# Mixer weights in float32 on 32-column parts of the array, a longer ring, and bias rows spread on the chip

**Trace summary.** How to read it: one execution, slowest core, us unless ns; L and a number is a source line. 1 busy time by engine, 2 the same in 40 slices (tenths; PEclk the granted TensorE clock), 3 DMA queues, 4 the chain that set the end, 5 groups by cost and what they waited for, 6 DMA issues and landing times.

```text
span 774.5 us, 7838 instructions; the slowest of 8 cores (766.4 to 774.5 us)
## 1 busy us (share of the span) xinstructions
PE 702.2 (91%) x3168; PEld 370.7 (48%) x3168; DVE 351.0 (45%) x440; ACT 273.6 (35%) x369; POOL 35.6 (5%) x31
## 2 busy tenths in 40 slices
PE   4998999898999889999999999999997879798865
PEld 3887866565553346555543334344342323332333
DVE  5675296978699998899921101101001010101101
ACT  5654476678871439866701101101001010101101
POOL 0220200600000000000000000000000000010000
PEclk9999999999999999999999999999999999999998
DMA  8999269999899999999999999999999999999995
GB/s 259 285 343 325 108 203 309 347 350 367 286 341 334 342 347 318 336 339 342 347 331 339 348 342 341 335 342 343 344 331 329 348 342 348 337 320 352 344 339 174
DMA packets 36583, 248.97 MB, mean 321 GB/s; under 512 B 4308, under 2 KB 5662, under 8 KB 6942
## 3 DMA queue, kind: packets, MB, share of 16 engines
q1 hardware_dynamic: 35008, 244.34, 92.7%
q10 hardware_dynamic: 1540, 4.13, 2.1%
HBM read 247.93 MB, written 0.52 MB: 321 GB/s over the span
## 4 chain that ended last, share of the span: by engine, by line
PE 44%; DVE 19%; DMA 18%; issue 14%; ACT 4%; POOL 0%; POOLq 0%; DVEq 0%; SPq 0%; ACTq 0%
DMA w_raw<-w_up_dram 13%; PE bank L1473 11%; DVE w_low L1096 10%; PE bank L1482 5%; PE bank L1464 4%; PE bank L1465 4%; PE bank L1466 4%; PE bank L1497 4%; PE bank L1498 3%; PE bank L1722 3%; PE bank L1499 3%; DMA g_fin<-g_final_dram 3%; DVE conv_prod L1190 2%; DVE c_near L1192 2%; ACT w_high L756 2%
## 5 line engine op out<-in xcount | busy, mean ns | idle before, releaser
L1096 DVE TENSOR_TENSOR w_low<-w_raw,w_high 128x2048 fp32r<-128x2048 f32 x86 | 194.9, 2286 | 41.9 <-ACT w_high L756 41.2
L756 ACT ACTIVATE w_high<-w_raw 128x2048 fp32r<-128x2048 f32 x86 | 163.0, 1911 | 47.9 <-PE bank L1466 31.6
L1473 PE MATMUL bank<-w_raw,h_plain 128*66 128x512 f32 x352 | 154.0, 593 | 5.7 <-DMA w_raw<-w_up_dram 5.7
L1399 DVE TENSOR_SCALAR f_sum<-f_near,par 128x64 f32<-128x64 f32 x44 | 10.8, 310 | 213.3 <-ACT f_near L1034 213.3
L1722 PE MATMUL bank<-w_raw,f_u 128*64 128x256 f32 x704 | 83.7, 383 | 23.3 <-DMA w_raw<-w_down_dram 23.3
L1473 PEld LDWEIGHTS bank<-w_raw,h_plain 128*66 128x66 f32 x352 | 47.3, 138 | 105.4 <-issue 101.6
L1482 PE MATMUL bank<-w_raw,h_plain 128*64 128x512 f32 x352 | 81.7, 600 | 8.5 <-DMA w_raw<-w_up_dram 8.4
L1464 PE MATMUL bank<-w_high,loc_high 128*66 128x512 f32 (+1 forms) x192 | 78.6, 409 | 8.3 <-DVE w_low L1096 8.3
L1024 ACT ACTIVATE f_gate<-bank,gate_scale 66x512 f32<-66x512 f32 x11 | 7.5, 683 | 217.5 <-PE bank L1473 217.5
L1722 PEld LDWEIGHTS bank<-w_raw,f_u 128*64 128x64 f32 x704 | 48.9, 137 | 57.6 <-DMA w_raw<-w_down_dram 22.9
L1465 PE MATMUL bank<-w_low,loc_high 128*66 128x512 f32 (+1 forms) x192 | 76.2, 397 | 0.0
(11 more groups left out here) (178 smaller groups left out, 656.5 us busy)
## 6 DMA issues: line engine op xcount, KB each, us to landing
w_raw<-w_up_dram SPq DMA_DIRECT2D x88, 1024.0 KB, 32.8
w_raw<-w_in_dram SPq DMA_DIRECT2D x63, 1024.0 KB, 15.5
w_raw<-w_down_dram SPq DMA_DIRECT2D x43, 1024.0 KB, 33.2
w_raw<-w_out_dram SPq DMA_DIRECT2D x16, 1024.0 KB, 9.5
w_raw<-w_attn_o_dram SPq DMA_DIRECT2D x8, 1024.0 KB, 13.8
w_raw<-w_conv_o_dram SPq DMA_DIRECT2D x8, 1024.0 KB, 7.6
kv_x<-xt_all_dram SPq DMA_DIRECT2D x3, 1024.0 KB, 13.9
gates<-b_in_dram ACTq DMA_DIRECT2D x2, 528.0 KB
```

The source lines that it names most:

```text
L756: act.activation(high, w_raw[s][:, :], ACT.Copy).then_inc(high_split, 1)
L1096: dve.tensor_tensor(low[:, :], raw[:, :], high, ALU.subtract).then_inc(low_split, 1)
L1473: ins = pe.matmul(ps, tokens[:, k0 + kk, :], w_raw[RING_SLOT[c]][:, block_cols(kk)], start=first and kk == 0, stop=last and kk == KQ - 1)
```

**Starting point.**

| what | value |
|---|---|
| median time of 3 runs | 776.71 us |
| the profiled execution's own time; its span | 776.25 us; 774.5 us |
| k and v chunks end, mixer matmuls begin | 105.4 us |
| last matmul of `w_out` in three parts | 379.9 us |
| TensorE, VectorE, ScalarE, GpSimd busy | 702.2, 351.0, 273.6, 35.6 us |
| moved by DMA | 248.97 MB, mean 321 GB/s |

**Computes.**

```python
h = rmsnorm(x, norm_mix_g)                       # x: 512 x 2048 float32
z = h @ w_in + b_in                              # q 1024 | k 512 | v 512 | GLU 2048 | gates 4096
q = rope(rmsnorm(q)); k = rope(rmsnorm(k))
a = block_attention(q, k, v) @ w_attn_o
c = u * sigmoid(ug)                              # u, ug: the halves of GLU
c = silu(layernorm(depthwise_conv(c, 31 taps))) @ w_conv_o
g_a, g_c = split(sigmoid(gates))
x = x + (g_a * a + g_c * c) @ w_out
h2 = rmsnorm(x, norm_ffn_g)
gt, val = split(h2 @ w_ffn_up)                   # 2048 x 11264
x = x + (silu(dwconv3(gt)) * val) @ w_ffn_down   # 5632 x 2048
y = rmsnorm(x, norm_final_g)
```

**Change tried.** All mixer chunks behind k and v are float32 without a split: the tokens of a block are cut into parts of 32, 32 and the rest (2 or 32), each on 32 columns of the array, so that a chunk is 12 matmuls in three waves of four. The sums of a group lie in four quarters of two banks; ScalarE copies the two parts that lie elsewhere to `spare`, and VectorE adds them with one more operation. The split stays for the k and v chunks, with 2 high buffers in place of 4; the ring has 12 slots in place of 10, the last v chunk and one more chunk have slots of their own, and the two high buffers take chunks once k and v are done. The last x load stands behind chunk index 12 and not 11. Each bias row is loaded to one partition and spread by GpSimd. The places of the small steps between chunks are set anew.

```diff
+N_HIGH = 2
+N_RING = 12
 PIECED = (0, 1, LAST_C)
 
 LOADS = {0: 2, LAST_C: KQ}
 X_LOADS = 2
 
-
...
-XT_LOAD_AFTER = {1: 1, 7: 2, 11: 3}
+XT_LOAD_AFTER = {1: 1, 7: 2, 12: 3}
...
+QUARTER = P // 4
+MAIN, SIDE = 0, 1
+WAVES = ((0, 0, MAIN, 0), (0, 1, MAIN, 1), (3, 0, SIDE, 2), (3, 1, SIDE, 3),
+         (1, 0, MAIN, 0), (1, 1, MAIN, 1), (0, 2, MAIN, 2), (2, 2, MAIN, 3),
+         (2, 0, MAIN, 0), (2, 1, MAIN, 1), (1, 2, MAIN, 2), (3, 2, MAIN, 3))
+WAVE_FIRST = ((0, 0), (0, 1), (3, 0), (3, 1), (0, 2), (2, 2))
+WAVE_LAST = ((2, 0), (2, 1), (3, 0), (3, 1), (1, 2), (3, 2))
...
@@ -224,24 +250,24 @@
 def plan_slots():
 
     return ([(-1, N_CHUNKS)] * N_RING
-            + [(-1, 12), (-1, 15)]
+            + [(-1, 14), (-1, 15)]
             + [(36, N_CHUNKS)]
-            + [(16, 32)]
-            + [(24, 78)]
-            + [(71, N_CHUNKS - 14)]
+            + [(19, 78)]
+            + [(61, N_CHUNKS - 14)]
             + [(V_END - 1, N_CHUNKS)] * 2
             + [(V_END - 1, 41)]
             + [(36, N_CHUNKS)]
             + [(42, N_CHUNKS)] * 2
             + [(OUT_C - 1, G_FIN_C - 1)]
-            + [(FFN_C - 1, N_CHUNKS)] * N_HIGH)
+            + [(V_END - 1, N_CHUNKS)] * N_HIGH
+            + [(V_END - 1, V_END - 1)]
+            + [(V_END - 2, TURN_C_AT[0] - 1)])
 
 
 ATT_SLOT = N_RING
 X_SLOT = ATT_SLOT + 1
 GLU_SLOT = X_SLOT + 1
-EARLY_SLOT = GLU_SLOT + 1
-BIAS_SLOT = EARLY_SLOT + 1
+BIAS_SLOT = GLU_SLOT + 1
...
@@ -587,13 +610,10 @@
                     sp.wait_ge(chunk_used, RING_BEFORE[c] + 1)
                 elif s == GLU_SLOT:
                     sp.wait_ge(c_turned, 2)
-                elif s == EARLY_SLOT:
-                    sp.wait_ge(kt_stored, KV_HEADS)
                 elif s == BIAS_SLOT:
                     sp.wait_ge(q_turned, 2)
                 elif s == NEAR_SLOT:
-                    sp.wait_ge(chunk_used, PLAIN_END)
-                    sp.wait_ge(c_low_ready, 2)
+                    sp.wait_ge(c_ready, 2)
                 elif KV_SLOT <= s < KT_SLOT:
                     sp.wait_ge(chunk_used, V_END)
                 elif s == KT_SLOT:
@@ -602,8 +622,10 @@
                     sp.wait_ge(o_summed, KV_HEADS)
                 elif s == K_SLOT:
                     sp.wait_ge(chunk_used, OUT_C)
-                elif s >= HIGH_SLOT:
-                    sp.wait_ge(chunk_used, FFN_C)
+                elif HIGH_SLOT <= s < LAST_V_SLOT:
+                    sp.wait_ge(chunk_used, V_END)
+                elif s == SQUARES_SLOT:
+                    sp.wait_ge(x_totalled, 1)
                 if c in PIECED:
                     loads = LOADS.get(c, 1)
...
+            pool.wait_ge(bqk_loaded, 16)
+            pool.partition_broadcast(b_qk[:, :], b_qk[0:1, :], channels=P).then_inc(bqk_spread, 1)
             pool.wait_ge(meansq_ready, 1)
...
+            pool.wait_ge(bglu_loaded, 16)
+            pool.partition_broadcast(glu[0:LOC, :, :].rearrange("p two n -> p (two n)"),
+                                     glu[0:1, :, :].rearrange("p two n -> p (two n)"),
+                                     channels=LOC).then_inc(bglu_spread, 1)
...
+            def fold_out(g):
+
+                act.wait_ge(chunk_used, group_end(g))
+                rest = group_rows(g) - OWN
+                act.activation(spare[g % 2][0:OWN, :], bank[2 + g % 2][OWN:P, :], ACT.Copy).then_inc(folded, 1)
+                act.activation(spare[g % 2][OWN:OWN + rest, :], bank[g % 2][3 * QUARTER:3 * QUARTER + rest, :],
+                               ACT.Copy).then_inc(folded, 1)
...
+            def add_up(g, out, bias):
+
+                rows = group_rows(g)
+                rstd = x_rstd[0:rows, TT:TT + 1]
+                dve.wait_ge(chunk_used, group_end(g))
+                step(dve.scalar_tensor_tensor(out=out, in0=bank[g % 2][0:rows, :], scalar=rstd, in1=bias,
+                                              op0=ALU.mult, op1=ALU.add))
+                dve.wait_ge(folded, 2 * g + 2)
+                return dve.scalar_tensor_tensor(out=out, in0=spare[g % 2][0:rows, :], scalar=rstd, in1=out,
+                                                op0=ALU.mult, op1=ALU.add)
+
             def glu_evacuate(n):
...
         def _(pe):
-            def three(c, ps, k0, high, low, first, last):
-
-                pe.wait_ge(low_split, pieces_done(c))
-                for kk in range(KQ):
-                    part = block_cols(kk)
-                    wh, wl = w_high[:, HIGH_AT[c], part], w_low[RING_SLOT[c]][:, part]
-                    start, stop = first and kk == 0, last and kk == KQ - 1
-                    pe.matmul(ps, high[:, k0 + kk, :], wh, start=start, stop=False)
-                    pe.matmul(ps, high[:, k0 + kk, :], wl, start=False, stop=False)
-                    ins = pe.matmul(ps, low[:, k0 + kk, :], wh, start=False, stop=stop)
+            def waves(c, g, k0, tokens, first, last):
+
+                pe.wait_ge(chunk_loaded[RING_SLOT[c]], 16 * RING_TURN[c])
+                for kk, third, home, quarter in WAVES:
+                    n = QUARTER if third < 2 else group_rows(g) - OWN
+                    rows = slice(QUARTER * quarter, QUARTER * quarter + n)
+                    ins = pe.matmul(bank[2 * home + g % 2][rows, :],
+                                    tokens[:, k0 + kk, QUARTER * third:QUARTER * third + n],
+                                    w_raw[RING_SLOT[c]][:, block_cols(kk)],
+                                    start=first and (kk, third) in WAVE_FIRST,
+                                    stop=last and (kk, third) in WAVE_LAST)
                 ins.then_inc(chunk_used, 1)
...
```

More of the change, by code:

```diff
@@ L123 @@
 N_COLS = _at
-XT_LOAD_AFTER = {1: 1, 7: 2, 11: 3}
+XT_LOAD_AFTER = {1: 1, 7: 2, 12: 3}
 LOC_LOAD_AFTER = 3
[L128 to L138, removed]
-GLU_PRODUCT_AT = (26, 34)
[L140 to L146, removed]
+KV_AT = (None, 1, 3, 4)
+LOC_AT = 2
+ROPE_GAIN_AT = 2
+K_AT = 8
+V_STORE_AT = 9
+TURN_K_AT = 11
+KT_STORE_AT = 12
+GLU_SIGMOID_AT = (25, 33)
+GLU_PRODUCT_AT = (26, 34)
+TURN_C_AT = (27, 36)
+C_STORE_AT = (28, 37)
+CONV_AT = (*range(29, 37), *range(38, 46))
+CONV_BIAS_AT = (38, 47)
+Q_SQUARE_AT = 17
 TURN_Q_AT = 19
-QT_STORE_AT = 21
+QT_STORE_AT = 20
+Q_SCALE_AT = 21
 PARAMS_LOAD_AT = 1
-BGLU_LOAD_AT = 18
-BQK_LOAD_AT = 5
-GATE_LOAD_AT = (10, 47)
+BGLU_LOAD_AT = 16
+BQK_LOAD_AT = 4
+GATE_LOAD_AT = (10, 43)
 SCORES_AT = 22
-MAX_AT = SCORES_AT + 4
-EXP_AT = MAX_AT + 1
-NORM_AT = EXP_AT + 1
+MAX_AT = SCORES_AT + 1
+EXP_AT = SCORES_AT + 2
+INVERT_AT = SCORES_AT + 3
+NORM_AT = SCORES_AT + 3
 TURN_AT = SCORES_AT + 4
[L159 to L172, removed]
+PT_AT = TURN_AT + 1
+SUM_AT = TURN_AT + 4
+O_AT = SUM_AT + 1
+LN_MEAN_AT = 49
+LN_SUB_AT = 51
+LN_SQUARE_AT = 52
+LN_VAR_AT = 53
+LN_ROOT_AT = 55
+LN_SPREAD_AT = 57
+LN_SCALE_AT = 59
+SILU_AT = 60
+C_PLAIN_AT = 61
+SIGMOID_AT = 61
+X_RES_LOAD_AT = 79
+TURN_M_AT = (76, 78, 80, 82)
+H_SQUARE_AT = (88, 89, 93)
+TURN_X_AT = (89, 90, 94)
+H2_STORE_AT = (90, 91, 95)
 TAPS_AT = 5
@@ L193, in down_chunk, with group_end, group_rows @@
     return gate_chunk(r + 1) + 8
-UNSPLIT = (*PLAIN, *range(FFN_C, N_CHUNKS))
-HALVED = [c for c in range(N_CHUNKS) if c not in UNSPLIT]
+HALVED = list(range(V_END))
 HIGH_AT = {c: n % N_HIGH for n, c in enumerate(HALVED)}
 HIGH_BEFORE = {c: HALVED[n - N_HIGH] for n, c in enumerate(HALVED) if n >= N_HIGH}
-def gate_bank(n):
-    return (2, 0, 1)[n % 3]
 KT_BANK = (4, 5, 6, 7)
 QT_BANK = (6, 7)
-C_BANK = (2, 3)
-GLU_BANK = (2, 3, 0, 1)
+C_BANK = 5
+LN_BANK = 7
+GROUPS = ([("q", n) for n in range(2)] + [("glu", n) for n in range(DQ)] + [("gate", n) for n in range(N_GATE)]
+          + [("attn", n) for n in range(DQ)] + [("conv", n) for n in range(DQ)] + [("out", n) for n in range(DQ)])
+G_OF = {what: g for g, what in enumerate(GROUPS)}
+def group_end(g):
+    kind, n = GROUPS[g]
+    if kind in ("q", "glu", "gate"):
+        return end_of(kind, n)
+    if kind == "out":
+        return OUT_C + OUT_ORDER.index((n, DQ - 1)) + 1
+    return MIX_C + MIX_ORDER.index((("attn", "conv").index(kind), n, 1)) + 1
+def group_rows(g):
+    return LOC if GROUPS[g][0] == "glu" else MIX
+G_AT = {group_end(g): g for g in range(len(GROUPS))}
+QUARTER = P // 4
[5 more added lines that the diff above has]
+WAVE_LAST = ((2, 0), (2, 1), (3, 0), (3, 1), (1, 2), (3, 2))
 G_FIN_C = gate_chunk(ROUNDS - 3)
@@ L262, in plan_ring @@
         slot = min((s for s in range(len(free_after)) if c <= last_chunk[s]), key=lambda s: free_after[s])
+        if c == V_END - 1:
+            slot = LAST_V_SLOT
         slots.append(slot)
@@ L349, in build @@
         probs_t = at("probs_t", [2, TT, MIX], F32, r_att + 2 * SEQ * 4)
-        loc_high = at("loc_high", [KD, LOC], F32R, r_loc)
+        loc_xg = at("loc_xg", [KD, LOC], F32, r_loc)
         loc_x = at("loc_x", [KD, LOC], F32, r_k)
[L353 to L357, removed]
+        spare = [at(f"spare{b}", [WIDE], F32, r_loc + KD * LOC * 4 + b * WIDE * 4) for b in range(2)]
+        m_plain = at("m_plain", [KD, MIX], F32, r_loc)
```

(196 more changed lines are left out.)

338 lines of the change are left out of this document (98 added, 240 removed).

**Estimate beforehand.** Bound over most of the span by streaming weights, 249 MB at some 344 GB/s (724 us). Terms: 777 - 12 (chunks ahead) - 5 (k transposes) - 9 (bias rows) = 751, some 5 us more off gives 746 us, range 731 to 766.

**Effect.** Change in run time: -1.1%.

The changed kernel takes 766.79 us against 776.25 us, a ratio of 0.9888 with the 95% interval 0.9874 to 0.9901: faster by 1.1%, and just above the stated range of 731 to 766 us. In the first four experiments every execution, of the kernel before too, ran at a granted clock near 0.85 on one die and took about 30 us longer; ratios are taken from the executions that did not.

The account below looks back on a forecast made before the run.

Parts of the forecast that it names:

- The bound: Most of the span: streaming weights, 249 MB at some 344 GB/s, 724 us; time above that mostly lost early.
- Four more chunks ahead, 12 us: During k and v chunks: more open buffers let about 4 more 1.05 MB chunks be fetched before the stall, some 12 us.
- 8 to 10 us for 2.6 MB of bias rows: Queue q10: bias rows no longer go to 66 to 128 partitions, saving 8 us by bytes, 10 by share.
- 5 us for the buffer that waited for the k transposes: Slow slice after the stall: no buffer waits for the k transposes any more, worth perhaps 5 us.
- TensorE's pace of 2.9 us for a chunk: Mixer: a chunk's 24 passes, four at a time, take 2.9 us, under the 3.05 us of a transfer.
- the last term: Plain chunks falling from 3.5 to 2.9 us each, and smoother supply: some 5 us more.

Follow-up runs that it names:

- the first four experiments: Changed kernel with old buffers, later x-tile work, DMA bias rows, or GLU rows spread before q's power, first tries: 809.15, 803.09, 808.81, 810.64 us.

**Why the prediction was wrong.**

The kernel takes 766.8 us in place of 776.3 because more buffers are open while TensorE works on the k and v chunks: with the buffers of the kernel before put back alone it took 1.0028 of the time before in place of 0.9888. That gain of 10.9 us was partly lost again, as the same change made the k and v chunks end later (6.4 us). The forecast was 746 us (731 to 766); the direction was right and the size was three times too large, 30 us against 9.5. Its steps:

- **The bound.** It said that loads set the end and that the losses lie in the k and v chunks, where the buffers are full. Right: from 230 us on both kernels move 339 to 341 GB/s, and a lead of 9.0 us at chunk 60 is still 10.2 us when the last load lands.
- **Four more chunks ahead, 12 us.** Right, and the main cause of the measured gain: 23 chunks were issued at the end of the k and v chunks and not 19, and the run without these buffers (and with the two that join after v closed) puts them at 10.9 us.
- **8 to 10 us for 2.6 MB of bias rows.** Wrong, and the largest miss. It divided bytes by the rate of a busy queue, though the first 2.1 MB move before 230 us, where the next chunk must often wait for a buffer that TensorE frees, and it put the spreading by GpSimd at nothing. With the rows loaded by DMA to all partitions that use them again the ratio was 0.9872 (0.9855 to 0.9890) against 0.9888: the bytes and the spreading together gave nothing. The spreading has a price of its own, 5.0 us of waiting of TensorE on the slowest core (1.2 to 5.2 on the eight). How much each of the two is worth alone was not separated; if all of the 5.0 us reached the end, the bytes were worth some 4 us (an estimate: 5.0 less the 0.0016 of 776 us between the two ratios).
- **5 us for the buffer that waited for the k transposes.** Wrong by a misread slice: slice 5 (97 to 116 us) was low because the k and v chunks last until 105.6 us, not because of a wait behind them. In the kernel before, none of the load queue's waits from 60 to 260 us was ended by the k transposes, and the queues were back at over 300 GB/s as soon as 110 us. No run took this part alone.
- **TensorE's pace of 2.9 us for a chunk.** Right, a little pessimistic: the eight chunks of `w_conv_o` took 21.3 us, 2.66 us each, so four parts of 32 columns do run side by side; in the kernel before the same chunks took 24.3 us. Past the mixer this gave no time: TensorE reached the FFN's first matmul at 372 us and not at 396, and there it waited 48 us for weights (28.2 + 11.9 + 8.0) where it had waited 37 (23.3 + 8.4 + 5.7). Whether the pace gave time earlier, as the last term (5 us for plain chunks and smoother supply) has it, is open; see the sum below.
- **Missed: the k and v chunks end later**, by 5 us on the slowest core (110.7 against 105.6) and by 7.7 us on the mean of the eight (109.7 against 102.0). With two high buffers in place of four the diff also moved the work on the last x tiles ahead of the split of chunk 5, which then waited for the x load; TensorE stood idle for 6.8 us. The forecast did not speak of the new places of the small steps before the end of the k and v chunks. With that work put behind the split, alone, these chunks ended at 103.0 us on the mean and the kernel took 0.9806 (0.9779 to 0.9832): 6.4 us lost here.
- **Missed: a new wait for GpSimd.** The spreading of the GLU bias row began 13 us after a power that GpSimd had just done, though its row had landed before, and TensorE waited 5.0 us behind it.

So the sum that the runs bear out is 776.3 - 10.9 for buffers, + 6.4 for the late k and v chunks, and 0 for the bias rows with their spreading: 772 us. Some 4 to 5 us of the gain to 767 are left over, which no run here gives to one part. The run with the buffers of before shows where they are made: it made good 5 us between the end of the k and v chunks and chunk 60. The array form acts there, as chunks go at 2.66 us, but it was never undone alone, so that it is the cause is argued and not shown.

The Trainium skill, page "TensorEngine Tiling (Array Packing)", section "Theoretical Speedup", gives up to 4 times where the small dimension, here the tokens on the stationary side, is at most 32. The trace agrees for float32: 24 recorded passes of 512 columns in 2.66 us are one per 0.11 us, where the FFN's passes of 512 columns on the whole array (66 tokens) take 154.0 us for 352, 0.44 us each. Two parts of 64 columns at 256 moving columns take 84.7 us for 704, 0.12 us each for half the width.

**What to carry to other kernels.**

Before a saving in bytes is counted at bytes over rate, look whether the load queue waits for a buffer later on than where they move: if it does, they can be worth much less (here 2.6 MB and the spreading that replaced them came to nothing), and what counts is the number of buffers and the moment at which the compute engine frees them. In a ring that runs full, a microsecond of the engine that frees buffers can be worth nearly one of the end (here k and v chunks that ended 6.7 us earlier moved the end by 6.4 us), even where that engine looks far from the bound of the whole; so when a change removes buffers of a pipeline, check the program order of every in-order engine for work that now stands behind a late load. Rate a new slow helper (here GpSimd) by who waits for its result, not by its busy time.

**What the runs showed of the hardware.**

- GpSimd's spreading took 2.30 us for a row of 2,048 numbers to 96 partitions, but began 9.3 to 13.3 us after a power that it followed directly (eight cores of the changed kernel), and, with their order exchanged, the power began 10.0 to 14.2 us after the spreading (eight cores). On the slowest core VectorE did nothing from 145 to 156 us, so GpSimd did not wait for it. Where GpSimd had waited over 11 us in between for something else (12.6 us for the first gate row, 24.2 us for q's squares), the next operation started at once: the gap is then hidden. The Trainium skill, page "GPSIMD Engine Reference", section "Instruction dispatch", says that the first call of a freshly loaded kernel costs about 6 us with no instruction visible in the profile; the gap here is of that kind in looks, and about twice as long. That it is code being loaded is not shown by any run here.
- A delay of like size came in the kernel before without any spreading: q's power, the first operation of GpSimd for 44.6 us, took 13.07 us on seven cores and 10.87 on the eighth, while VectorE was busy with low parts of weights (on the slowest core 13.00 us of the 13 from 143 us on); in the changed kernel, which has no such splits there, it took 1.69 us. What held it is not shown.
- In the 6.8 us in which TensorE had nothing to do ahead of chunk 5, the granted clock fell to half, 1.2 GHz, and stayed there to 78 us, 3.4 us into the work behind the gap; with a gap of 0.24 us at the same place it stayed at 2.4 GHz. The first matmuls behind the long gap stood 0.4 to 0.6 us apart and not 0.23, so the gap costs more than its own length.
